# Gates and branches of the latent tiles: both tiles at once before, tile by tile after

**Trace summary.** One profiled execution on the slowest core, in us unless ns is written; L12 is line 12 of the kernel. 1 busy time (PEld: TensorE's weight loads), 2 busy tenths in 40 slices (PEclk: granted clock), 3 DMA queues, 4 the chain that ended last, 5 costly groups with the idle time before them and its releaser, 6 DMA issues.

```text
span 3711.0 us, 37573 instructions
## 1 busy us (share of the span) xinstructions
PE 2580.5 (70%) x13356; PEld 1594.7 (43%) x13356; DVE 1865.4 (50%) x4778; ACT 471.7 (13%) x1223; POOL 1661.3 (45%) x1540
## 2 busy tenths in 40 slices
PE   8898567888985544766684885887898720566277
PEld 6687455544875233333452144653477620000011
DVE  1334987312428456743458348832143588844801
ACT  2312012300111111110000001231011100000000
POOL 0001377342002446644447756754400067777775
PEclk8898788898987666867787997898998865866599
DMA  9666689776456998978899988996735489999998
GB/s 349 238 244 246 246 336 377 272 287 244 175 211 243 373 403 336 398 284 326 298 362 386 409 332 297 398 349 247 291 128 215 180 297 350 390 409 406 337 406 320
DMA packets 275221, 1149.89 MB, mean 310 GB/s; under 512 B 32425, under 2 KB 35529, under 8 KB 234589
## 3 DMA queue, kind: packets, MB, share of 16 engines
q0 software_dynamic: 221184, 805.40, 57.2%
q1 hardware_dynamic: 46392, 332.04, 22.7%
q10 hardware_dynamic: 7460, 10.06, 0.7%
HBM read 1143.40 MB, written 3.94 MB: 309 GB/s over the span
## 4 chain that ended last, share of the span: by engine, by line
PE 31%; POOL 27%; DMA 16%; DVE 14%; issue 10%; ACT 2%; ACTq 1%; DVEq 0%; SPq 0%; POOLq 0%
POOL rows L2240 27%; PE bank L922 9%; DMA rows<-in_peer_u,picked 8%; DMA rows<-in_peer_v,picked 8%; PE bank L925 5%; PE bank L897 4%; PE bank L1220 3%; DVE rows L2172 3%; PE bank L1178 2%; PE bank L1152 2%; PE bank L844 1%; PE bank L886 1%; PE bank L854 1%; ACTq L1552 1%; DVE arena L1794 0%
## 5 line engine op out<-in xcount | busy, mean ns | idle before, releaser
L2240 POOL DMA_INDIRECT rows<-in_peer_u,picked x768 | 912.9, 1189 | 1458.8 <-DVEq L1802 518.2
L2172 DVE CUSTOM_DVE_ANT_0 rows<-rows,h 128x1024 f32<-128x1024 f32 x768 | 924.4, 1225 | 443.9 <-DMA rows<-in_peer_u,picked 430.8
L2240 POOL DMA_INDIRECT rows<-in_peer_v,picked x768 | 748.1, 974 | 563.4 <-PE bank L1220 367.8
L1220 PE MATMUL bank<-rows,spread 128*32 128x512 f32 x3072 | 777.9, 690 | 301.8 <-DMA rows<-in_peer_v,picked 275.9
L1220 PEld LDWEIGHTS bank<-rows,spread 128*32 128x32 f32 x3072 | 112.6, 116 | 917.1 <-DMA rows<-in_peer_v,picked 743.2
L897 PE MATMUL bank<-ring,hT 128*128 128x256 f32 x1920 | 475.0, 408 | 10.1 <-ACT hT L1316 10.0
L897 PEld LDWEIGHTS bank<-ring,hT 128*128 128x128 f32 x1920 | 390.4, 207 | 75.3 <-ACT hT L1316 11.1
L922 PE MATMUL bank<-hT,ring 128*128 128x128 f32 (+1 forms) x2176 | 363.5, 323 | 18.6 <-ACT arena L1280 11.8
L922 PEld LDWEIGHTS bank<-hT,ring 128*128 128x128 f32 x2176 | 326.2, 201 | 57.0 <-issue 21.9
L1832 DVE TENSOR_TENSOR arena<-bank,arena 128x128 f32<-128x128 f32 (+1 forms) x144 | 48.4, 336 | 359.9 <-ACT arena L1375 358.1
L844 PE MATMUL bank<-cst,picked 128*128 128x128 f32 x12 | 4.8, 401 | 310.7 <-DVEq L2203 293.4
(11 more groups left out here) (228 smaller groups left out, 2287.8 us busy)
## 6 DMA issues: line engine op xcount, KB each, us to landing
ring<-in_blocks SPq DMA_DIRECT2D x290, 1024.0 KB, 8.3
rows<-in_blocks SPq DMA_DIRECT2D x22, 1024.0 KB, 6.6
rows<-in_peer_u,picked POOLq DMA_INDIRECT x768, 6.7
rows<-in_peer_v,picked POOLq DMA_INDIRECT x768, 7.2
arena<-in_keys ACTq DMA_DIRECT2D x4, 1024.0 KB, 8.0
out<-x SPq DMA_DIRECT2D x3, 512.0 KB, 7.0
states<-in_states ACTq DMA_DIRECT2D x2, 520.0 KB, 11.9
x<-in_x_sample SPq DMA_DIRECT2D x1, 1024.0 KB, 20.5
```

Of the source, the lines that this page charges most:

```text
L1220: last = pe.matmul(bank[EXPERT_BANKS[hf]][at:at + 32, :], spread_w[:, w0:w0 + 32], r[:, hf * 512:(hf + 1) * 512], start=c == 0, stop=c == 31)
L2172: row_used(v.tensor_tensor_reduce(out=r, in0=r, in1=h2[:, local(t), :], scale=1.0, scalar=0.0, op0=ALU.mult, op1=ALU.add, accum_out=act2[: ...
L2240: g.indirect_dma_start(row[m % ROWS], None, flat[kind], bass.IndirectOffsetOnAxis(ap=at, axis=0))\
```

**Old kernel.**

| what | value |
|---|---|
| time, median of 3 runs | 3686.07 us (3684.07 to 3708.23) |
| the profiled execution: its own time / span | 3713.13 us / 3711.0 us |
| busy share PE, DVE, POOL, ACT | 70%, 50%, 45%, 13% |
| L922 gate matmuls | x2176 from the ring, 363.5 us busy, 323 ns mean |
| L925 branch matmuls | x1056, 182.8 us busy, 317 ns mean |
| DMA in all | 1149.89 MB, mean 310 GB/s |
| gathered rows (q0) | 805.40 MB, 57.2% of the 16 DMA engines' span |
| weights and other loads (q1) | 332.04 MB, 22.7% |
| chain that ended last, largest shares | PE 31%, POOL 27%, DMA 16%, DVE 14% |

**Reference program.**

```python
def merge_branches(ys, gates, w_branch, w_out):
    g = jax.nn.sigmoid(gates.reshape(B, T, N_BRANCH, D_MODEL))      # gates = h @ w_in[:, gate columns]
    proj = jnp.einsum('btne,ned->btnd', jnp.stack(ys, axis=2), w_branch)
    return jnp.sum(g * proj, axis=2) @ w_out

def peer_ffn(h, wq, keys, u, v):
    q = (x @ wq).reshape(N, PEER_HEADS, 2, PEER_QDIM // 2)
    s = jnp.einsum('nhpd,hpkd->nhpk', q, keys)
    ...  # top 16 of each half, top 16 of their sums: experts, gate
    a = jax.nn.gelu(jnp.einsum('nkd,nd->nk', u[eb], xb), approximate=False)
    return jnp.einsum('nk,nkd->nd', gb * a, v[eb])
```

**Modification.** The latents' merges are done per tile (`t` is now always given). All 32 of tile 1 come beside the scan (21 beside the `C` units, three beside the norm, eight in the last unit). All 32 of tile 2 come after them, in a chain of their own ahead of tile 2's output: in the static order eight lie among tile 1's norm, transposes and first query groups as the eight of branch 2 did, and 24 behind tile 1's four query groups. The context stages keep their 32, three instead of one of them beside the norm. The choice gets two sets of buffers: tile 1 uses space in `work` and in the latents' part of the arena, tiles 0 and 2 the space behind. As `work` is also used by the modulation of layer 1, its start waits for the choice of tile 1.

```diff
-def norm_merges(s):
-    return FIRST_MERGES[len(FIRST_MERGES) - len(tiles(s)):]
+NORM_MERGES = FIRST_MERGES[len(FIRST_MERGES) - 3:]
 def c_fill(s):
     gaps = 4 if s % 2 == 0 else 6
-    some = FIRST_MERGES[:len(FIRST_MERGES) - len(tiles(s))]
+    some = FIRST_MERGES[:len(FIRST_MERGES) - len(NORM_MERGES)]
+def later_merges(s, t):
+    if t == 2:
+        return list(enumerate(MERGES))
+    return [(i, MERGES[i]) for i in range(len(FIRST_MERGES), len(MERGES))] if s % 2 == 0 else []
...
-            c += [(("C", s, g // 2, g % 2), 12.0 + 2.8 * nt * len(some))]
+            c += [(("C", s, g // 2, g % 2), 12.0 + 2.8 * len(some))]
...
-    c += [(("N", s, 2), 4.0), (("norm", s, 1, 0), 4.0), (("Y", s, 2), 4.0), (("norm", s, 1, 1), 3.0)]
-    c += [(("L", s, 2, j), 2.8) for j in range(2)]
-    c += [(("head", s, 1), 6.0)] + [(("L", s, 2, j), 2.8) for j in (2, 3)]
-    for i in range(4):
-        c += [(("q", s, 1, i), 8.0)] + ([(("L", s, 2, j), 2.8) for j in range(4, 8)] if i == 0 else [])
+    def later(a, b):
+        return [(("L", s, 2, i), 2.8) for i in range(a, b)]
+    c += later(0, 2) + [(("norm", s, 1, 0), 4.0)] + later(2, 3) + [(("norm", s, 1, 1), 3.0)] + later(3, 4)
+    c += [(("head", s, 1), 6.0)] + later(4, 8) + [(("N", s, 2), 4.0)]
+    c += [(("q", s, 1, i), 8.0) for i in range(2)] + [(("Y", s, 2), 4.0)] + [(("q", s, 1, i), 8.0) for i in range(2, 4)]
+    c += later(8, len(MERGES))
     c += [(("out", s, hf, 2), 8.0) for hf in range(2)]
...
-    out[:, T:T + w] ... o.yT[n][:, k, cols]        (cols: both tiles where t is None)
+    out[:, T:T + P] ... o.yT[n][:, k, cols]        (cols: one tile)
...
+        choices = [pick_buffers(behind(1024), behind(2048), behind(1024), behind(704)),
+                   pick_buffers(late.cv_flat[:, 0:1024], work[:, 0:2048], work[:, 2048:3072], late.kd_rest)]
+        def choice(t):
+            return choices[t % 2]
...
+                        act.wait_ge(sem("idx_ready"), n_of(0, 1) + 1)      # ahead of layer 1's modulation
...
-                    yield from in_turn(tail(1), chain_of(norm_beside(2), last_merges(2), tail(2)))
+                    yield from in_turn(tail(1), norm_beside(2), chain_of(merges_later(2), tail(2)))
```

More of the change, by code:

```diff
@@ L218, in attention_segments @@
     else:
-        c += [(("L", s, ts[0], j), 2.8) for j in range(KC)]
+        c += [(("L", s, 0, i), 2.8) for i, _ in later_merges(s, 0)]
     c += [(("out", s, hf, ts[0]), 8.0) for hf in range(2)]
@@ L252, in expert_segments @@
     for t in ts:
-        c += [(("c", s, t, 0), 3.0), (("c", s, t, 1), 2.0), (("c", s, t, 2), 2.0)]
+        c += [(("c", s, t, 0), 3.0), (("c", s, t, 1), 0.0), (("c", s, t, 2), 4.0)]
         if t + 1 in ts:
@@ L301, in afters @@
             out["A", s, 0] = [("pick", s - 1, 0, last_step)]
+        if s == 2:
+            out["m", s, 0] = [("pick", s - 1, 1, last_step)]
         if s >= 2:
@@ L393, in fill, with merge @@
         return (f[0], layer(s), f[1])
-    def merge(n, j):
-        return ("gb", s, n, j, None)
+    def merge(n, j, t):
+        return ("gb", s, n, j, t)
     if kind == "m":
@@ L434, in attention_jobs @@
         t, _ = c_units(s)[u]
-        some = [merge(n, j) for n, j in c_fill(s)[2 * u + half]]
-        some += [("gb", s, LAST_N, j, ts[0]) for j in last_fill(s, u, half)]
+        some = [merge(n, j, ts[0]) for n, j in c_fill(s)[2 * u + half]]
+        some += [merge(LAST_N, j, ts[0]) for j in last_fill(s, u, half)]
         if half == 0:
@@ L445, in attention_jobs @@
     if kind == "N":
-        return [merge(n, j) for n, j in norm_merges(s)] if seg[2] == ts[0] else []
+        return [merge(n, j, ts[0]) for n, j in NORM_MERGES] if seg[2] == ts[0] else []
     if kind == "Y":
@@ L449, in attention_jobs @@
     if kind == "L":
-        return [("gb", s, LAST_N, seg[3], seg[2])]
+        return [merge(*MERGES[seg[3]], seg[2])]
     if kind == "out":
@@ L609, in layout @@
             o.qTA = take(4 * T).rearrange("p (b t) -> p b t", b=4)
-            o.cv = tiled(CH * (CD + 1)).rearrange("p t (h e) -> p t h e", h=CH)
+            o.cv_flat = take(CH * (CD + 1) * nt)
+            o.cv = o.cv_flat.rearrange("p (t h e) -> p t h e", t=nt, h=CH)
             o.qTD = take(4 * T).rearrange("p (b t) -> p b t", b=4)
@@ L640, in behind, with pick_buffers, take @@
             return arena[:, at:at + width]
[L642 to L652, removed]
+        def pick_buffers(qTp, S2, rep, rest):
+            o, at = Layout(), [0]
+            def take(width):
+                at[0] += width
+                return rest[:, at[0] - width:at[0]]
+            o.qTp = qTp.rearrange("p (a b n) -> p a b n", a=2, b=4)
+            o.S2 = S2.rearrange("p (b k) -> p b k", b=16)
+            o.rep = rep
+            o.tops = take(128).rearrange("p (b k) -> p b k", b=8)
+            o.ixs_u = take(128).bitcast(u32).rearrange("p (b k) -> p b k", b=8)
+            o.ixs_f = take(128).rearrange("p (b k) -> p b k", b=8)
+            o.pos, o.pos_p = (take(64).bitcast(u32).rearrange("p (h k) -> p h k", h=4) for _ in range(2))
+            o.pos_f, o.e_a, o.e_b = (take(64).rearrange("p (h k) -> p h k", h=4) for _ in range(3))
+            return o
+        late = lay[1]
+        choices = [pick_buffers(behind(1024), behind(2048), behind(1024), behind(704)),
+                   pick_buffers(late.cv_flat[:, 0:1024], work[:, 0:2048], work[:, 2048:3072], late.kd_rest)]
+        def choice(t):
+            return choices[t % 2]
         keysT = arena[:, ARENA - 2048:ARENA].rearrange("p (b k) -> p b k", b=16)
@@ L908, in fill, with merge @@
                             mod_sums(l, f[1])
-                def merge(n, j, t=None):
+                def merge(n, j, t):
                     if j == 0:
[L914 to L917, removed]
+                        wait_emptied(pe, "yT", s, n, t)
+                    cols = slice(local(t) * P, (local(t) + 1) * P)
                     wb = block(pe, "wb", s, n, j // 4, t).rearrange("p (c n) -> p c n", c=4)
@@ L921, in merge @@
                     for k in range(KC):
-                        pe.matmul(out[:, 0:w], wg[:, k, (j % 2) * P:(j % 2 + 1) * P], o.hT[:, k, cols],
+                        pe.matmul(out[:, 0:P], wg[:, k, (j % 2) * P:(j % 2 + 1) * P], o.hT[:, k, cols],
                                   start=k == 0, stop=k == KC - 1)
                     for k in range(4):
-                        last = pe.matmul(out[:, T:T + w], wb[:, k, (j % 4) * P:(j % 4 + 1) * P], o.yT[n][:, k, cols],
+                        last = pe.matmul(out[:, T:T + P], wb[:, k, (j % 4) * P:(j % 4 + 1) * P], o.yT[n][:, k, cols],
                                          start=k == 0, stop=k == 3)
@@ L1091, in unit @@
                     for n, j in some[2 * u]:
-                        merge(n, j)
+                        merge(n, j, ts[0])
                     for j in last_fill(s, u, 0):
@@ L1132, in norm_beside @@
                     if t == ts[0]:
-                        for n, j in norm_merges(s):
-                            merge(n, j)
+                        for n, j in NORM_MERGES:
+                            merge(n, j, t)
                     yield "Y", s, t
@@ L1137, in norm_beside, with merges_later @@
                     y_transposed(LAST_N, (t,))
[L1139 to L1142, removed]
+                def merges_later(t):
+                    for i, (n, j) in later_merges(s, t):
+                        yield "L", s, t, i
+                        merge(n, j, t)
                 def output(t):
@@ L1184, in head @@
                         for k in range(4):
-                            last = pe.matmul(out[:, k * P:(k + 1) * P], qTp[:, i % 2, k, :], keysT[:, 4 * i + k, :],
+                            last = pe.matmul(out[:, k * P:(k + 1) * P], choice(t).qTp[:, i % 2, k, :], keysT[:, 4 * i + k, :],
                                              start=True, stop=True)
@@ L1196, in attention @@
                 yield from norm_beside(ts[0])
-                yield from unit(units - 1) if s % 2 else last_merges(ts[0])
+                yield from unit(units - 1) if s % 2 else merges_later(ts[0])
                 if s % 2 == 0:
@@ L1583, in head @@
                         elif t != ts[0]:
-                            wait_filled(act, "sc", s, ts[0], i + 2)
+                            wait_filled(act, "sc", s, ts[0], 3)
                         for j in range(4 * i, 4 * i + 4):
-                            copy_out(("q", s, t, j), qTp[:, i % 2, j % 4, :], P)
+                            copy_out(("q", s, t, j), choice(t).qTp[:, i % 2, j % 4, :], P)
                         if i == 0 and t == ts[0] and s:
                             act.wait_ge(sem("idx_ready"), n_of(l, ts[0]))
-                        copy_out(("sc", s, t, i), S2[:, local(t), 4 * i:4 * i + 4, :])
+                        copy_out(("sc", s, t, i), choice(t).S2[:, 4 * i:4 * i + 4, :])
                 units = len(c_units(s))
@@ L1598, in attention @@
                 else:
```

(66 more changed lines are left out.)

13 lines of the change are left out of this document (6 added, 7 removed).

**Outcome.** Faster: a run takes 2.6% less time than it did.

The kernel takes 3595.24 us (median of 9 runs, 3587.24 to 3607.02) against 3694.53 us before (10 runs, 3684.07 to 3708.23): ratio 0.9735, 95% interval 0.9716 to 0.9754, about 98 us less. The profiled execution after took 3597.4 us; that of before, at 3713.13 us, lies some 19 us above its median, so differences between the two traces add up to 115 us and are a little too large.

The account below looks back on a forecast made before the run. TensorE was taken to bound the latents' scan, DMA and VectorE the stretch behind the queries. Per layer 60 - 30 = 30 us gained, less about 10 for waits, 40 us in all: 3648 us, range 3590 to 3712.

Parts of the forecast that it names:

- the main mechanism: Beside the latents' scan TensorE is the bound; the second tile's merges, 64 us, move behind the first tile's queries, where TensorE idles.
- 24 merges shrink and bring the first tile 60 us forward in each layer: Before the first tile's output: each merge 2.68 instead of 5.18 us, so its queries, choice and gathers start 60 us earlier.
- 10 us a layer lost to waits for the v gathers of the context: In the scan: gathers of v have less matmul work to hide behind, losing about 10 us a layer.
- 30 us a layer lost as weights collide with the gathers: Behind the queries: 18 MB more weights a layer, 50 us of DMA, 20 in half-idle DMA time, some 30 colliding with gathers.
- The second tile's queries come a little later, but its experts are wanted only after some 176 gathers: Behind the first tile's queries: the second tile's queries slip a little, with some 176 gathers before its experts are wanted; no loss counted.

**Why the time fell by more than twice what was predicted.**

The main cause of the measured outcome is TensorE time taken out from ahead of the first latent tile's output. In each latents stage 24 merges were done there for both tiles at 5.18 us each; the first tile's half takes 2.68 us, so 60 us a layer move behind that output. With the double width put back for TensorE alone, and everything else as after the change, the kernel took 3690.18 us, ratio 0.9998 to before: the whole gain of 98 us (ratio 0.9735) was gone. What the new order gives (38 us, below) and what the second tile's later merges cost (37 us beside the wide merges) cancel there.

The prediction said 3648 us, 3590 to 3712 (its own sum, 3686 less 40, gives 3646). The direction and the main mechanism were right, and the measured 3595.24 us lies just inside the range; but the gain foreseen, 40 us, was well under half of the 98 us measured. For both layers together it was 120 us for narrower merges, less 20 for waits, less 60 for weights. The runs give 119 us for the narrower merges, 38 more for the order, and 59 less for the later merges. Term by term:

- **24 merges shrink and bring the first tile 60 us forward in each layer: right.** In layer 0 TensorE's time for merges in the stretch that holds the scan fell from 158.1 to 96.5 us. The stretch itself shrank by 71 us in layer 0 and 59 us in layer 1 between the traces; with the double width put back for TensorE alone it grew again by 52 and 47 us. With no second-tile merges to pay for later, narrowing alone took the ratio from 0.9897 to 0.9574, 119 us against the 120.
- **10 us a layer lost to waits for the v gathers of the context: too large.** In that stretch TensorE waited for v rows 24.3 and 24.1 us (layer 0 and 1) before, and 20.2 and 25.7 us after. With the double width put back for TensorE alone it waited 17.3 and 20.5 us, so narrowing lengthened these waits by 3 and 5 us.
- **The term that was missing: the second tile's work between the first tile's queries and its choice.** This is the step that failed most. Before, four merges of the second tile stood between the first tile's first two query groups, and the second tile's output stood on VectorE ahead of the choice. After, the queries take 34 instead of 44 us and the first gather follows the last query after 41 instead of 52 us, 21 us a layer. The first u gather so comes 95 and 83 us earlier within its layer, not 50. With the order alone changed, all eight of tile 2's last merges behind the queries and no merge done twice, the kernel took 3654.66 us, ratio 0.9897: 38 us for something that the prediction had at nothing. Part of the lead is lost again: the second tile's output now stands among the first tile's u gathers. In layer 0 they take 316 us instead of 295 (317 with the order alone changed), while VectorE's waits for rows stay the same (103.4 us before, 104.9 after); new are some 9 us of VectorE's work and one wait of 9.0 us for that output.
- **30 us a layer lost as weights collide with the gathers: right in size by luck, wrong in its cause.** With the 24 later merges left out altogether, and the last eight all behind the queries, the ratio was 0.9574 against 0.9735: 59 us for both layers, where the prediction had 60. But with 16 of the second tile's 24 loads of 1 MB left out in each layer (the change adds 18) the ratio was 0.9698, some 14 us for both layers and hardly over 28. Most of the price is the merges' place in the engines' queues and what they push back. In layer 1 the first tile's u gathers take 242 us with them and 215 without, 238 with the few loads. In layer 0 the second tile's v gathers take 194 us with them and 165 without: the later merges hold back layer 1's context work until its queries stand in TensorE's queue among the v sums, and the weights of these queries among the gathered rows. The remaining part is eight merges that again stand ahead of the first tile's queries, as eight did before (48 against 32 us from output to first query); next to the kernel before, that is no loss.
- **The second tile's queries come a little later, but its experts are wanted only after some 176 gathers: right.** Counted from the first v gather of the context, they came 36 us later in layer 0 and 47 us later in layer 1. The second tile's first u gather still followed the first tile's last by some 88 us in layer 0 and 63 us in layer 1, as before.

What stays open: of the 20 us by which VectorE waits longer for rows in layer 1's u gathers than without the later merges, some 6 go with the loads, and no run shows what makes the other 14. How the 29 us in layer 0's v gathers divide between TensorE's queue and the 9 MB of loads is open too.

The Trainium skill, "Perfetto Trace Analysis", section "Optimization Strategy" (under "Identifying Performance Opportunities"), advises for kernels whose most-contended engine changes over time to interleave the regimes. The traces agree as far as TensorE goes: it was busy 194.5 of 215 us beside the scan and 27.7 of 175 us beside the gathers, and moving its work over paid. They add a price, since the second regime was VectorE's, busy 149.9 of those 175 us, and the DMA engines', busy 88% of them.

**What to carry to other kernels.**

Where tile after tile feeds a long stretch that hardly uses the engine which bounds the stretch ahead, do only the first tile's share ahead of it, even if weights must be loaded again: here the shift gave 119 us and cost 59, and leaving out almost as many loads as it added gave back some 14 of these. List everything of the second tile that stands in any engine's queue between the first tile's result and its use, not only the part that is meant to move: here that was worth 38 us. Price moved work by the queue it lands in and by what it pushes back: here that was more than its bytes. The second tile's output, moved behind the first tile's choice, made the first tile's u gathers of layer 0 some 20 us longer.

**What the runs showed of the hardware.**

TensorE's granted clock was higher where the later merges stood in its gaps. From the first output to the first gather of layer 1 it was busy 113.35 of 122 us after the change, at a granted clock of 1.00, the upper of its two levels (2.4 GHz) throughout; without the later merges, and with the last eight behind the queries, it was busy 82.03 of 106 us, at 0.86 in the mean of both levels.

While only v rows were gathered, in layer 0's last v stretch, the DMA engines moved 404 to 406 GB/s in the kernel before and in the two without merges done twice. The Trainium skill, "DMA: Bandwidth & Descriptors", section "Specifications", gives about 358 GB/s of HBM bandwidth per core, a stack's 716 GB/s divided by two cores. With one core at work these traces show more than that half.
